# The turned residual sum of a transformer block, summed by products into PSUM in place of transposes of a finished sum

## The chip, the cores and the metric

The kernel runs on the eight cores of one Trainium2 chip, one program on all of them, each with its own rows of the sequence. The metric is the device time in microseconds of the slowest core. A core has a TensorE (matrix products into PSUM), a VectorE and a ScalarE (which read and write PSUM and SBUF), a GpSimd, a SyncE (which issues the transfers here) and 16 DMA engines.

## The reference

One block of a network on a sequence of 1024 tokens, width 1024, float32. A mixer (a state-space part, a dilated attention and a forgetting attention) gives `mixed`; what follows is what the change touches:

```python
x = x + rms_norm(mixed @ w_out[l], g_post_mix[l])      # the residual sum

h = rms_norm(x, g_pre_ffn[l])
gate, up = jnp.split(h @ w_gate_up[l], 2, axis=-1)
x = x + rms_norm((jax.nn.silu(gate) * up) @ w_down[l], g_post_ffn[l])
```

`rms_norm(x, g)` is `x * rsqrt(mean(x*x) + 1e-6) * g`. The feed-forward width is 2816.

## The kernel before

Each core computes 128 tokens of its own, so a tile of the tail is 128 tokens by 1024 columns. Every engine's program is written out by hand in order, with semaphores between the engines; nothing is planned or reordered by a tool.

The large products are each made of three float32r products of rounded parts (`three`: high times high, high times low, low times high). So each operand tile and each weight panel is split: ScalarE copies it to a rounded high part (`panels_high`, `mixed_quarter_high`), VectorE subtracts to get the low part (`panels_low`, `mixed_quarter_low`). The weights of the tail are 74 panels of 128 by 1024 floats (512 KB each): 8 of the out-projection (panels 0 to 7), then per chunk of 256 feed-forward columns four panels of gate and up and, two chunks later, two of down. Panels 8 to 11 are gate_up(0), 12 to 15 gate_up(1). SyncE issues their loads in order; the load of panel 24 and that of 25 wait for `x2_done` to reach 4, most others for a panel buffer to come free.

The stretch in question goes like this. TensorE ends the out-projection z (banks 7 and 3 of PSUM, one half of the columns each: `Z_BANK`) and runs `keep_busy(8, 5)`, eight products of the identity with itself whose result nobody reads. ScalarE makes the squares of z for the norm; VectorE multiplies z by the gain row (`gained`, into `xu`), finishes the norm's scale (`stat(ZN, 4)`), and makes the residual sum in quarters of 256 columns (`scaled_and_added`: `xu` times the scale plus the own tokens `xo`), one `x2_done` each. TensorE transposes each quarter when it is there (`mixed_turned`, two 128 by 128 tiles, banks 0, 1, 6, 7: `H2_BANK`). ScalarE copies the turned quarter, times the next norm's gain, to `h2_hi`; VectorE makes `h2_lo`. Then gate_up(0) begins, its part i with panel 8 + i and quarter i. The norm of the sum itself (`X2`) is applied later, after the gate product; ScalarE takes its squares from `xu`.

VectorE's program after the norm's scale: quarter sums 0 and 1, `gained` of the last quarter, sums 2 and 3; `h2_lo` of quarters 0 and 1; panel 9; `h2_lo` of quarters 2 and 3; panels 10 and 11; the norm's mean; panel 12; the norm's scale; panels 13 and on.

`pe.transpose` is a TensorE operation of one instruction; a plain float32 `pe.matmul` is two. `kf` is a 128 by 512 buffer of the attention stage, out of use in the tail.

Of the kernel before, what the change touches and what calls it, by code (L numbers as in the profile page):

```python
# [21 lines left out]
P = 128  # L22
D = 1024
SEQ = 1024
KT = D // P
# [19 lines left out]
CW = 256  # L45
CHUNKS = D_FF // CW
VF = ATT_W + NH
PAIRS = NH
# [21 lines left out]
for i in range(PANELS):  # L70
    if i < len(RAW_START):
        slot, last = RAW_START[i], None
    elif i in RAW_JOINS:
        slot, last = RAW_JOINS[i], None
    else:
        last = min(i_ for i_ in range(i) if i_ not in RAW_LAST)
# [36 lines left out]
SSM, DSA, FOX, ZN, X2, ON = range(len(NORMS))  # L113


def block_kernel(nc, x_t, x_own, valid, lnc_dram, gains, ffn_gains, gain_rows, w_u, w_q, w_vd, w_vf, w_k, w_panels,
                 s_par, s_bc, rows, w_glu, b_f, out_t):
    f32, f32r, bf16 = mybir.dt.float32, mybir.dt.float32r, mybir.dt.bfloat16
    ALU, ACT = mybir.AluOpType, mybir.ActivationFunctionType

    ctx = ExitStack()
    with ctx:
        cum_dram = nc.dram_tensor("cum_scratch", (NH, SEQ), f32, kind="Internal").ap()

        def sem(name):
            return ctx.enter_context(nc.semaphore(name))

        def sem_list(name, n):
# [8 lines left out]
        mix_in, tail_rows_in, last_in, out_stored = (sem(n) for n in ("mix_in", "tail_rows_in", "last_in", "out_stored"))  # L137
# [12 lines left out]
        v_mm, v_high, v_split, kw_high, kw_split, k_mm, k_evac, k_high, k_low = (sem(n) for n in (  # L150
            "v_mm", "v_high", "v_split", "kw_high", "kw_split", "k_mm", "k_evac", "k_high", "k_low"))
# [8 lines left out]
        att_scaled, mix_mm, mix_high, mix_split, z_half, x2_done, ht_mm, h2_high, h2_split = (  # L160
            sem(n) for n in ("att_scaled", "mix_mm", "mix_high", "mix_split", "z_half", "x2_done", "ht_mm", "h2_high",
                             "h2_split"))
# [2 lines left out]

        norm_sums, norm_means, norm_seeds, x2_scale = (sem(n) for n in ("norm_sums", "norm_means", "norm_seeds", "x2_scale"))
        norm_firsts = sem("norm_firsts")

        def sb(name, shape, dt=f32):
            return ctx.enter_context(nc.sbuf_tensor(name, shape, dt))  # L170

        def region(name, nbytes, *phases):

            out = {}
            for phase_no, tensors in enumerate(phases):
                with ExitStack() as phase:
                    for no, (n, shape, dt) in enumerate(tensors):
                        if n == "skip":
                            phase.enter_context(nc.sbuf_tensor(f"{name}_skip{phase_no}_{no}", [P, shape], mybir.dt.uint8))
                        else:  # L180
# [67 lines left out]
        sq, e1, e8, two, mt, hs, fz, lnc, vld, fb, mix_row, xo, xu, post_row, zo = (  # L248
            rD[n] for n in ("sq", "e1", "e8", "two", "mt", "hs", "fz", "lnc", "vld",
                            "fb", "mix_row", "xo", "xu", "post_row", "zo"))  # L250
# [5 lines left out]
        bbt, kf = rI["bbt"], rI["kf"]  # L256
# [4 lines left out]
        ident = sb("ident", [P, P])  # L261
# [14 lines left out]
        start = sb("start", [P, 2, NJ])  # L276
        st = sb("st", [P, 6, 5])
        ps = ctx.enter_context(nc.psum_tensor("ps", [P, 8, HALF], f32))
# [15 lines left out]
        Z_BANK = (7, 3)  # L294
# [51 lines left out]
        def half(h):  # L346
            return slice(h * HALF, (h + 1) * HALF)

        H2_BANK = (0, 1, 6, 7)
        MIX_BANK = (4, 5, 6)  # L350

        def quarter(c):
            return slice(c * CW, (c + 1) * CW)

        def tok(m):
            return slice(m * P, (m + 1) * P)
# [7 lines left out]
        def stat(i, n):  # L364
            return st[:, i, n:n + 1]
# [35 lines left out]
        SUMS = [*NORMS.values()]  # L401
# [490 lines left out]
        def _(dve):  # L892
            chain = [0]

            def link(ins):

                chain[0] += 1
                ins.then_inc(dve_chain, 1)
                dve.wait_ge(dve_chain, chain[0])
# [172 lines left out]
            last = slice(NC - 1, NC)  # L1072
# [47 lines left out]
            def probs_low(u):  # L1120
                for b in range(2):
                    dve.wait_ge(pt_high, 2 * u + b + 1)
                    m = seen_tiles(u, b)
                    tt(pt[:, m, 1, :], two_banks(4).rearrange("p (k n) -> p k n", n=P)[:, m], pt[:, m, 0, :].bitcast(f32),
                       ALU.subtract).then_inc(pt_low, 1)
# [61 lines left out]
            def panels_low(first, last):  # L1187

                for i in range(first, last):
                    dve.wait_ge(panel_high, i + 1)  # L1190
                    hi, lo = panel(i)
                    tt(lo, raw(i), hi.bitcast(f32), ALU.subtract).then_inc(panel_low, 1)
# [67 lines left out]
            tt(k_lo[:, 1, half(1)], kf[:], k_hi[:, 1, half(1)].bitcast(f32), ALU.subtract).then_inc(k_low, 1)  # L1260
            mixed_low(0, slice(0, 4), quarters(7))
            probs_low(9)

            row_max(10)
            head_out(8)
# [15 lines left out]
            for k in range(3):  # L1281
                cols = slice(ATT_W + k * P, ATT_W + (k + 1) * P)
# [19 lines left out]
            def gained(out, y, row_):  # L1302

                return dve.scalar_tensor_tensor(out=out, in0=y, scalar=-0.5, in1=row_, op0=ALU.mult, op1=ALU.mult)

            dve.wait_ge(tail_rows_in, 48)
            sum_of_first(ZN)
            gained(xu[:, half(0)], ps[:, Z_BANK[0], :], post_row[:, half(0)])
            sum_of_both(ZN)
            gained(xu[:, quarter(2)], ps[:, Z_BANK[1], 0:CW], post_row[:, quarter(2)])  # L1310
            norm_rstd_doubled(dve, link, ZN, stat(ZN, 0))
# [1 line left out]
            def mixed_quarter_low(c):  # L1313
                dve.wait_ge(h2_high, c + 1)
                for k in (2 * c, 2 * c + 1):
                    ins = dve.scalar_tensor_tensor(out=h2_lo[:, k, :], in0=ps[:, H2_BANK[c], tok(k % 2)],
                                                   scalar=fg_sb[:, k:k + 1], in1=h2_hi[:, k, :].bitcast(f32), op0=ALU.mult,
                                                   op1=ALU.subtract)
                ins.then_inc(h2_split, 1)

            def scaled_and_added(out, y, i, x):

                return dve.scalar_tensor_tensor(out=out, in0=y, scalar=stat(i, 4), in1=x, op0=ALU.mult, op1=ALU.add)

            for c in range(4):
                if c == 2:
                    link(gained(xu[:, quarter(3)], ps[:, Z_BANK[1], CW:], post_row[:, quarter(3)]))
                cols = quarter(c)
                scaled_and_added(xu[:, cols], xu[:, cols], ZN, xo[:, cols]).then_inc(x2_done, 1)
            mixed_quarter_low(0)  # L1330
            mixed_quarter_low(1)
            panels_low(9, 10)
            mixed_quarter_low(2)
            mixed_quarter_low(3)
            panels_low(10, 12)
            norm_mean(dve, link, X2, D, 2)
            panels_low(12, 13)
            norm_rstd(dve, link, X2)
# [169 lines left out]
        def _(pe):  # L1508
# [6 lines left out]
            def keep_busy(n, bank=7):  # L1515

                for _ in range(n):
                    pe.matmul(ps[:, bank, 0:P], ident[:], ident[:], start=True, stop=True)  # L1518
# [74 lines left out]
            for h in range(2):  # L1593
                last = pe.matmul(ps[:, 4 + h, :], ones_f[:], diag[:, 4 * h:4 * h + 4, :].rearrange("p m n -> p (m n)"),
                                 start=True, stop=True)
# [6 lines left out]
            for t in range(TS):  # L1602
                for n in range(2):
                    at = (t % 2) * SSM_W + n * P
                    last = pe.transpose(ps[0:NC, t // 2, at:at + P], ud_c[:, n, t, 0:NC], ident[:])
# [5 lines left out]
            for a in range(4):  # L1611
                for b in range(4):
                    last = pe.transpose(ps[:, a, b * P:b * P + NC], ug[0:NC, 4 * a + b].rearrange("p t c -> p (t c)"),
                                        ident[0:NC, 0:NC])
# [4 lines left out]
            for a in range(2):  # L1619
                for n in range(2):  # L1620
                    last = pe.transpose(ps[:, 7, tok(2 * a + n)], ud[:, n, WINDOW + a * P:WINDOW + (a + 1) * P], ident[:])
# [22 lines left out]
            for n in range(2):  # L1644
                for g in range(2):
                    pairs = uot[:, g, 4 * n:4 * n + 4].rearrange("p j a c -> p (j a c)")
                    last = pe.transpose(ps[:, 7, tok(2 * n + g)], pairs, ident[:])
# [270 lines left out]
            for k in range(5, KT):  # L1918
                pe.wait_ge(mix_split, k - 2)
                mixed([k])  # L1920
            keep_busy(8, 5)

            def mixed_turned(c):

                pe.wait_ge(x2_done, c + 1)
                for k in (2 * c, 2 * c + 1):
                    last = pe.transpose(ps[:, H2_BANK[c], tok(k % 2)], xu[:, tok(k)], ident[:])
                last.then_inc(ht_mm, 1)

            def gate_up(j, parts=range(GATE_UP)):  # L1930
# [135 lines left out]
```

## Time and profile before

| | |
|---|---|
| time, median of 3 runs | 367.4 us (366.88 to 370.39) |
| the profiled execution, its own time | 367.12 us |
| its span, first to last instruction, slowest core (core 4) | 365.3 us |
| spans of the eight cores | 361.8 to 365.3 us |
| TensorE busy | 344.8 us, 94% of the span |
| VectorE, ScalarE, GpSimd busy | 263.4, 196.8, 102.0 us |

The page gives one execution on the slowest core. PE is TensorE's products, PEld its weight loads, DVE VectorE, ACT ScalarE, POOL GpSimd, SP SyncE and SPq its transfers. A line such as L1304 is a line of the kernel's source. Times of instructions are microseconds from the start of the span. In a timeline, a bracket tells how long the engine was idle before, and what ended that. PEclk, in the table by stretch, is the clock that TensorE was granted, 1.00 being 2.4 GHz and 0.50 being 1.2 GHz.

### The profile page before, as it was taken

To read this page: it belongs to the slowest core of one execution; us is meant where nothing else is said; L and a number is where in the kernel's file an instruction comes from. 1 tells how busy PE (TensorE), PEld (TensorE's weight loads), DVE (VectorE), ACT (ScalarE), POOL (GpSimd) and SP (SyncE) were. 2 spreads that over 40 slices of the span, in tenths; PEclk is the share of its full clock that TensorE was granted. 3 is DMA by queue.
4 is the path that set the end of the run, shared out by engine and by line. 5 is a ranking of instruction groups with operands and counts; after the bars stand their busy time and mean duration, and the time that the engine had idled before them with its cause. 6 is when DMAs were issued, how large, how long until landed. Compare 5 with 4: busy or idle time off the path is not lost.

```text
span 365.3 us, 5066 instructions; the slowest of 8 cores (361.8 to 365.3 us)
## 1 busy us (share of the span) xinstructions
PE 344.8 (94%) x1890; PEld 298.0 (82%) x1890; DVE 263.4 (72%) x370; ACT 196.8 (54%) x322; POOL 102.0 (28%) x110
## 2 busy tenths in 40 slices
PE   6999999999969999989999999888999999999993
PEld 6878899998859989768999987765778888888882
DVE  5699996799998367653411255798999877777763
ACT  6679666020143753735111244979886777766642
POOL 5899999910379101432200010000000000000000
PEclk9989999999987899999999999999988888888999
DMA  6997200008033201591000369879999999998001
GB/s 153 267 259 276 117 2 2 0 9 252 33 112 85 92 0 39 169 313 61 2 0 0 122 178 326 297 202 291 336 337 340 342 292 339 334 345 294 3 0 58
DMA packets 19133, 60.98 MB, mean 167 GB/s; under 512 B 2328, under 2 KB 4632, under 8 KB 19108
## 3 DMA queue, kind: packets, MB, share of 16 engines
q1 hardware_dynamic: 19108, 60.66, 52.2%
q8 instruction: 15, 0.25, 0.3%
q14 instruction: 10, 0.08, 0.1%
HBM read 60.10 MB, written 0.55 MB: 166 GB/s over the span
## 4 chain that ended last, share of the span: by engine, by line
PE 65%; DVE 22%; issue 4%; DMA 3%; ACT 3%; POOL 2%; DVEq 0%; SPq 0%; POOLq 0%; ACTq 0%
PE ps L1511 17%; PE ps L1512 16%; PE ps L1513 16%; PE ps L1539 6%; DVE tm L902 3%; DVE zz L1051 3%; PE ps L1518 2%; DMA fb<-cum_scratch 2%; DVE more L902 2%; DVE zz L902 2%; PE ps L1755 2%; DVE slot_lo L902 1%; PE ps L1768 1%; DMA cum_scratch<-fz 1%; DVE mt L902 1%
## 5 line engine op out<-in xcount | busy, mean ns | idle before, releaser
L1511 PE MATMUL ps<-slot_hi,op_hi 128*128 128x384 f32 (+1 forms) x120 | 41.6, 347 | 0.0
L1375 POOL TENSOR_TENSOR k_lo<-kf,k_hi 128x512 fp32r<-128x512 f32 (+2 forms) x11 | 16.4, 1486 | 87.8 <-ACT k_hi L625 87.8
L1512 PE MATMUL ps<-slot_lo,op_hi 128*128 128x384 f32 (+1 forms) x120 | 40.7, 339 | 0.0
L1513 PE MATMUL ps<-slot_hi,op_lo 128*128 128x384 f32 (+1 forms) x120 | 40.6, 339 | 0.0
L1511 PE MATMUL ps<-op_hi,kw_hi 128*128 128x512 f32 (+2 forms) x96 | 37.1, 387 | 3.6 <-POOL kw_lo L1375 2.7
L1512 PE MATMUL ps<-op_lo,kw_hi 128*128 128x512 f32 (+2 forms) x96 | 35.8, 373 | 0.0
L1513 PE MATMUL ps<-op_hi,kw_lo 128*128 128x512 f32 (+2 forms) x96 | 35.6, 371 | 0.0
L1003 DVE SCALAR_TENSOR_TENSOR vs<-ps,rn,vs 128x384 fp32r<-128x384 f32 x14 | 8.6, 615 | 24.2 <-ACT vs L601 24.0
L902 DVE TENSOR_TENSOR split_a<-panel_raw,split_a 128x1024 fp32r<-128x1024 f32 x21 | 24.9, 1218 | 1.0 <-ACT split_a L731 1.0
L625 ACT ACTIVATE k_hi<-kf 128x512 fp32r<-128x512 f32 (+2 forms) x12 | 6.7, 562 | 33.6 <-DVE kf L902 33.5
L1511 PEld LDWEIGHTS ps<-op_hi,kw_hi 128*128 128x128 f32 x96 | 19.4, 202 | 6.4 <-POOL kw_lo L1375 2.9
L902 DVE TENSOR_TENSOR pt<-ps,pt 128x512 fp32r<-128x512 f32 (+1 forms) x24 | 14.3, 620 | 13.6 <-ACT pt L692 13.4
L1375 POOL TENSOR_TENSOR e<-e,more 128x8 f32<-128x8 f32 (+6 forms) x20 | 23.5, 1197 | 0.8
L1511 PEld LDWEIGHTS ps<-slot_hi,op_hi 128*128 128x128 f32 x120 | 22.6, 188 | 1.1 <-DVE slot_lo L902 0.8
L1512 PEld LDWEIGHTS ps<-slot_lo,op_hi 128*128 128x128 f32 x120 | 22.7, 189 | 0.0
L1513 PEld LDWEIGHTS ps<-slot_hi,op_lo 128*128 128x128 f32 x120 | 22.6, 188 | 0.0
L601 ACT ACTIVATE vs<-ps,rn 128x384 fp32r<-128x384 f32 x14 | 8.1, 580 | 26.7 <-PE ps L1513 26.7
L731 ACT ACTIVATE split_a<-panel_raw 128x1024 fp32r<-128x1024 f32 x21 | 21.4, 1057 | 0.0
L1513 PEld LDWEIGHTS ps<-op_hi,kw_lo 128*128 128x128 f32 x96 | 19.2, 200 | 2.6
L1512 PEld LDWEIGHTS ps<-op_lo,kw_hi 128*128 128x128 f32 x96 | 19.4, 202 | 2.1
L875 ACT ACTIVATE hid_hi_t<-ps 128x256 fp32r<-128x256 f32 x11 | 4.2, 385 | 30.5 <-PE ps L1950 30.5
L683 ACT ACTIVATE pr<-ps,nm 128x704 f32<-128x704 f32 (+1 forms) x12 | 11.8, 982 | 13.9 <-DVE nm L1118 13.9
(342 smaller groups left out, 973.8 us busy)
## 6 DMA issues: line engine op xcount, KB each, us to landing
panel_raw<-w_panels SPq DMA_DIRECT2D x30, 512.0 KB, 9.2
more<-w_panels SPq DMA_DIRECT2D x14, 512.0 KB, 12.0
raw_d<-w_panels SPq DMA_DIRECT2D x14, 512.0 KB, 11.9
raw_m<-w_panels SPq DMA_DIRECT2D x7, 512.0 KB, 11.7
xt<-x_t SPq DMA_DIRECT2D x6, 512.0 KB, 9.7
kw_raw<-w_k SPq DMA_DIRECT2D x6, 512.0 KB, 4.4
fb<-cum_scratch SPq DMA_DIRECT2D x6, 512.0 KB, 6.3
raw_h<-w_panels SPq DMA_DIRECT2D x5, 512.0 KB, 10.5
```

The source lines that it names most:

```text
L601: act.activation(vs[:, m, :, 0:DH], ps[:, bank, 0:ATT_W].rearrange("p (h d) -> p h d", d=DH), ACT.Copy, scale=rn[:, m:m + 1]).then_inc(v_h ...
L683: act.activation(pr[:, cols], two_banks(SCORE_BANK[u])[:, at], ACT.Exp, scale=-1.0, bias=nm[:, u:u + 1], accum_out=den[:, u:u + 1]).then_i ...
L731: act.activation(panel(i)[0], raw(i), ACT.Copy).then_inc(panel_high, 1)
L902: return dve.tensor_tensor(out, a, b, op)
L1003: dve.scalar_tensor_tensor(out=vs[:, m, :, DH:2 * DH], in0=ps[:, bank, 0:ATT_W].rearrange("p (h d) -> p h d", d=DH), scalar=rn[:, m:m + 1] ...
L1051: return dve.tensor_tensor_scan(out=row, data0=decay[:].rearrange("p j c -> p (j c)"), data1=row, initial=0.0, op0=ALU.mult, op1=ALU.add)
L1375: return pool.tensor_tensor(out, a, b, op)
L1511: pe.matmul(out, w_hi, x_hi, start=first, stop=False)
L1512: pe.matmul(out, w_hi, x_lo, start=False, stop=False)
L1513: return pe.matmul(out, w_lo, x_hi, start=False, stop=last)
L1518: pe.matmul(ps[:, bank, 0:P], ident[:], ident[:], start=True, stop=True)
L1539: ins = pe.matmul(ps[:, 2 * n + h, :], w[:, k, tok(n)], x[:, k, half(h)], start=first, stop=last)
```

## The change

The transposed residual sum is no longer a transpose. Since it is the own tokens turned plus (gained z, not yet scaled) turned and scaled per token, it is summed in PSUM: `xo` tile as the stationary operand times the identity, and the `xu` tile times a diagonal matrix that holds the norm's scale. Both are plain float32 products. The first, for the even tile of a bank, is 256 wide, over the identity and 128 columns of zeros, which clears the bank's second half. Own-token products k = 0 to 5 are issued before `keep_busy`, 6 and 7 after it, as bank 7 still holds z. VectorE builds the diagonal in `kf` from the identity, and earlier, after `probs_low(9)`, puts the identity and the zeros beside it. The residual sum itself, needed for the norm and the end, is made afterwards in two halves. In VectorE's program the four `mixed_quarter_low` now come first, then these two halves, then panels 9, 10 and 11.

```diff
@@ VectorE, in the attention stage
             probs_low(9)
+            dve.wait_ge(k_low, 2 * PAIRS)
+            dve.tensor_copy(kf[:, P:2 * P], ident[:])
+            dve.memset(kf[:, 2 * P:3 * P], 0.0).then_inc(beside_set, 1)
 
             row_max(10)
@@ VectorE, after the out-projection
-            gained(xu[:, half(0)], ps[:, Z_BANK[0], :], post_row[:, half(0)])
+            gained(xu[:, half(0)], ps[:, Z_BANK[0], :], post_row[:, half(0)]).then_inc(gained_parts, 1)
...
+            dve.tensor_scalar(kf[:, 0:P], ident[:], stat(ZN, 4), None, ALU.mult).then_inc(scale_diag, 1)
+            gained(xu[:, quarter(3)], ps[:, Z_BANK[1], CW:], post_row[:, quarter(3)]).then_inc(gained_parts, 1)
             for c in range(4):
-                if c == 2:
-                    link(gained(xu[:, quarter(3)], ps[:, Z_BANK[1], CW:], post_row[:, quarter(3)]))
-                cols = quarter(c)
-                scaled_and_added(xu[:, cols], xu[:, cols], ZN, xo[:, cols]).then_inc(x2_done, 1)
-            mixed_quarter_low(0)
-            mixed_quarter_low(1)
-            panels_low(9, 10)
-            mixed_quarter_low(2)
-            mixed_quarter_low(3)
-            panels_low(10, 12)
+                mixed_quarter_low(c)
+            dve.wait_ge(ht_mm, 4)
+            for h in range(2):
+                scaled_and_added(xu[:, half(h)], xu[:, half(h)], ZN, xo[:, half(h)]).then_inc(x2_done, 2)
+            panels_low(9, 12)
@@ TensorE, after the out-projection
-            keep_busy(8, 5)
+            pe.wait_ge(tail_rows_in, 48)
+            pe.wait_ge(beside_set, 1)
+            for k in range(KT):
+                if k == 6:
+                    keep_busy(8, 5)
+                    pe.wait_ge(gained_parts, 1)
+                    pe.wait_ge(norm_sums, SUMS[ZN] + 1)
+                if k % 2 == 0:
+                    pe.matmul(ps[:, H2_BANK[k // 2], 0:2 * P], xo[:, tok(k)], kf[:, P:3 * P], start=True, stop=False)
+                else:
+                    pe.matmul(ps[:, H2_BANK[k // 2], tok(1)], xo[:, tok(k)], ident[:], start=False, stop=False)
 
             def mixed_turned(c):
 
-                pe.wait_ge(x2_done, c + 1)
+                pe.wait_ge(scale_diag, 1)
+                if c == 3:
+                    pe.wait_ge(gained_parts, 2)
                 for k in (2 * c, 2 * c + 1):
-                    last = pe.transpose(ps[:, H2_BANK[c], tok(k % 2)], xu[:, tok(k)], ident[:])
+                    last = pe.matmul(ps[:, H2_BANK[c], tok(k % 2)], xu[:, tok(k)], kf[:, 0:P], start=False, stop=k % 2 == 1)
                 last.then_inc(ht_mm, 1)
```

## Rows read from the trace of the kernel before

**Rows 1.** The page's head: span, then busy time, share and instructions by engine.

```profile
span 365.3 us, 5066 instructions; the slowest of 8 cores (361.8 to 365.3 us)
...
PE 344.8 (94%) x1890; PEld 298.0 (82%) x1890; DVE 263.4 (72%) x370; ACT 196.8 (54%) x322; POOL 102.0 (28%) x110
```

**Rows 2.** Waits of TensorE from 254 us on: total us, times, longest.

```profile
PE ps L1511 <- DVE split_c L902: 0.5, 1, 0.5
```

**Rows 3.** Busy time by stretch, core 4: length; PE, PEld, DVE, ACT, POOL; PEclk, DMA share, GB/s.

```profile
250.00:255.00 5.00, 3.33 (x18) 2.13 (x18) 4.83 (x15) 4.24 (x14) 0.00 (x0) 1.00 0.99 280
255.00:260.00 5.00, 4.39 (x18) 3.02 (x17) 4.96 (x10) 3.69 (x9) 0.00 (x0) 1.00 1.03 362
260.00:265.00 5.00, 5.00 (x21) 3.86 (x21) 4.79 (x8) 4.99 (x6) 0.00 (x0) 0.92 0.99 317
...
335.00:340.00 5.00, 5.00 (x21) 4.17 (x20) 5.00 (x7) 3.98 (x5) 0.00 (x0) 0.81 0.32 129
340.00:345.00 5.00, 5.00 (x23) 4.11 (x22) 3.00 (x5) 2.74 (x4) 0.00 (x0) 0.92 0.02 5
```

**Rows 4.** Timeline of TensorE, core 4: start, length, engine, line, operation, tiles, count.

```profile
248.71 1.95 PE L1518 MATMUL ps<-ident 128*128 128x128 f32 x16
...
251.82 0.83 PE L1927 MATMUL ps<-ident,xu 128*128 128x128 f32 x4 [1.17 <-DVE xu L1323]
...
253.99 0.50 PE L1511 MATMUL ps<-split_k,h_hi 128*128 128x512 f32 x1
...
257.90 0.47 PE L1511 MATMUL ps<-split_c,h_hi 128*128 128x512 f32 x1 [0.53 <-DVE split_c L902]
...
262.22 0.50 PE L1511 MATMUL ps<-split_c,h_hi 128*128 128x512 f32 x1
```

**Rows 5.** Timeline of VectorE and ScalarE, core 4, same columns.

```profile
251.29 0.88 DVE L1323 SCALAR_TENSOR_TENSOR xu<-xu,st,xo 128x256 f32<-128x256 f32 x2
...
252.30 2.39 ACT L844 ACTIVATE h_hi<-ps,fg_sb 128x128 fp32r<-128x128 f32 x8 [0.59 <-PE ps L1927]
...
253.33 1.12 DVE L1316 SCALAR_TENSOR_TENSOR h_lo<-ps,fg_sb,h_hi 128x128 fp32r<-128x128 f32 x4
...
254.37 1.22 DVE L902 TENSOR_TENSOR split_k<-more,split_k 128x1024 fp32r<-128x1024 f32 x1
...
257.67 1.22 DVE L902 TENSOR_TENSOR split_c<-raw_d,split_c 128x1024 fp32r<-128x1024 f32 x1
...
260.94 1.23 DVE L902 TENSOR_TENSOR split_c<-panel_raw,split_c 128x1024 fp32r<-128x1024 f32 x1
...
262.08 3.49 DVE L902 TENSOR_TENSOR split_a<-panel_raw,split_a 128x1024 fp32r<-128x1024 f32 x3
```

**Rows 6.** Prices: timeline (TensorE) of two products, then a line's group (mean ns).

```profile
128.15 1.02 PE L1832 MATMUL ps<-wg,gt 128*128 128x256 f32 x4
129.01 0.33 PE L1779 MATMUL ps<-ident,ot 128*128 128x64 f32 x2
...
L1323 DVE SCALAR_TENSOR_TENSOR zo<-zo,st,xu 128x512 f32<-128x512 f32 x2 | 1.4, 748 | 0.0
```

**Rows 7.** Stretches of cores 0, 4 and 6 (core 6: PE alone), then core 6's timeline.

```profile
245.00:262.00 17.00, 15.35 (x69) 11.79 (x68) 15.04 (x33) 14.82 (x30) 0.00 (x0) 0.90 1.01 322
...
245.00:262.00 17.00, 14.73 (x70) 10.70 (x68) 15.03 (x32) 14.84 (x31) 0.00 (x0) 1.00 1.00 310
...
253.00:254.00 1.00, 1.00 (x5) 0.60 1.01 344
...
256.00:257.00 1.00, 1.00 (x4) 0.69 1.08 352
...
257.94 0.39 PE L1511 MATMUL ps<-split_c,h_hi 128*128 128x512 f32 x1
```

**Rows 8.** VectorE's timeline at `row_max(10)`, core 4.

```profile
226.49 1.23 DVE L1118 CUSTOM_DVE_ANT_0 ps<-ps,fb 128x1024 f32<-128x1024 f32 x1 [0.25 <-PE ps L1719]
```

**Rows 9.** The page's transfers: tile, queue, count, KB each, median us from issue to landing.

```profile
raw_m<-w_panels SPq DMA_DIRECT2D x7, 512.0 KB, 11.7
```

More of the change, by code:

```diff
@@ L167, in block_kernel @@
         norm_firsts = sem("norm_firsts")
+        gained_parts, scale_diag, beside_set = sem("gained_parts"), sem("scale_diag"), sem("beside_set")
         def sb(name, shape, dt=f32):
```

## The prediction

> **What bounds the kernel now.** I read the page first, then the waits of the TensorE from 254 us on, then the busy time by stretch, and last the timeline of the 20 us around the edit. TensorE is busy for 94% of the span, VectorE for 72% [rows 1]. From 254 us to the end TensorE waits for another engine once, 0.5 us for a VectorE split [rows 2]; in stretches such as 260 to 265 and 335 to 345 us it is busy all the time [rows 3]. So whatever comes late at 262.2 us, where that wait ends, is late at the end too. Before that point it is another engine that sets the pace: VectorE is busy 4.83 of 5.00 us from 250 to 255 and 4.96 of 5.00 from 255 to 260, TensorE only 3.33 and 4.39 [rows 3]. The edit lies there.
>
> The order of that stretch, on the slowest core: the out-projection has its last matmul streamed at 248.71, where the eight filler products of `keep_busy` begin and take 1.95 us; the transposes start at 251.82, one wait for VectorE before them; gate_up(0) starts at 253.99, its third panel at 257.90 after a wait for a split, the second panel of gate_up(1) at 262.22 after another [rows 4]. VectorE meanwhile scales and adds (251.29), makes the low halves `h2_lo` (253.33, four at a time), and **between two quarter pairs** already splits panel 9 (254.37 to 255.59); panel 11 is done at 258.89 and panel 13 at 262.17 [rows 5]. Panel 13 ready at 262.17 and TensorE starting on it at 262.22 is the wait that ends last.
>
> **The change, part by part.** The sum starts from the profiled execution: span 365.3 us, time 367.12 us (1.8 us around the span); the median of the three runs is 367.4, so the two stand 0.3 us apart.
>
> *What TensorE gains.* A plain float32 product is two instructions. Eight fillers of 128 columns are 16 instructions in 1.95 us, 0.244 us a product [rows 4]; the 256-column float32 product of the gate projection starts at 128.15 and what follows it starts at 129.01, so two products cost 0.86 us, 0.43 each [rows 6]. These are the shapes that the edit adds, so I use both prices as they stand. Own tokens k = 0 to 5 are three of each: 3 x 0.43 + 3 x 0.244 = 2.02 us, from 248.71 to 250.73. Then the fillers, which the edit puts behind them: 1.95, to 252.68. Then k = 6 and 7: 0.67, to 253.35. The waits before these (`gained_parts` 1, the diagonal at about 251.5) are over by then. The eight z products cost 8 x 0.244 = 1.95, to 255.30; the first quarter is issued at 253.84. In the old order a pair of transposes starting at 251.82 let ScalarE begin at 252.30 [rows 4, 5]; four transposes span 0.83 us [rows 4], so about 0.22 us of the 0.48 is the pair's issue and 0.26 the tail. So ScalarE begins at 254.10, not 252.30: 1.8 us late.
>
> *What VectorE loses.* Four quarter sums (two take 0.88 us, [rows 5]) become two half sums; the same operation at 512 wide takes 0.748 [rows 6], some 1.45 for two against 1.76: 0.3 us less work. The diagonal adds one operation of 128 wide; a 256-wide one takes 0.44 [rows 5], so I take 0.2. VectorE's work is a tie. Its order is not. It now does all four `mixed_quarter_low` first, waits for all eight z products, makes the half sums, and only then splits panels 9, 10 and 11. ScalarE's eight `h2_hi` take 2.39 us [rows 5], 0.6 a quarter, and pace it: from 254.10 to 256.50; `h2_lo` follows each quarter and ends at 257.11 (0.56 a quarter, from four in 1.12, [rows 5]); the half sums end at 258.56. Until 254.7 VectorE has nothing to do from about 252.1 on, 2.6 us that were full before. Panels follow at 1.16 us each (three in 3.49, [rows 5]): panel 9 is done at 259.75 (was 255.59), 10 at 260.9, 11 at 262.05 (was 258.89). From panel 11 to 13, with the norm's small steps between, the old trace needs 262.17 - 258.89 = 3.28, so panel 13 comes at 265.3 (was 262.17).
>
> *What TensorE makes of it.* Panel 8 was split long before, so the first part of gate_up(0) starts at about 255.35 and ends at 256.75; a panel is six matmuls and about 1.4 us (257.90 to 262.22 holds three panels, [rows 4]). Then it waits for panel 9 until 259.85: 3.1 us of nothing. Four panels later it stands at 259.85 + 4 x 1.4 = 265.45 and finds panel 13 split. It was there at 262.22: **+3.2 us**.
>
> Bounds of this term: were the new products no dearer than the transposes they replace (four in 0.83 us, the last of them some 0.27 long: 0.14 or less apart), TensorE would be at the z products by 251.6, when the diagonal is there too, `h2_lo` would end at 255.1, and panel 11 would be split at 260.05: +1.2. The upper end is one more such gap as 0.38 us before [rows 4]: +3.6. I take +3.2, since the prices are of the same shapes.
>
> *The clock.* On seven of the eight cores the granted clock averages 0.90 from 245 to 262 us; core 4 alone has 1.00 [rows 7]. On core 6 it fell to 0.50, the 1.2 GHz level: 0.60 of a microsecond's mean at 253, 0.69 at 256, so from 253.2 to 256.6 [rows 7]. Before that TensorE had done nothing but eight transposes since the fillers (on core 4 from 250.66 to 253.99, [rows 4]). There it cost nothing: the third panel of gate_up(0) began at 257.94 on core 6 and 257.90 on core 4 [rows 4, 7], as VectorE was later still. In the changed order TensorE stands still for 3.1 us, and when it resumes VectorE is ahead of it. If the clock falls as the pause ends and stays down as long as on core 6, it is down from about 259.8 to 263.2, all of it needed: half of that, less what falls into the last of the pause, is lost, **+1.6 us**. Bounds: 0 (no fall, as on core 4) and 1.7. I take 1.6, as seven of eight cores fell in a break of 3.3 us that held transposes, and this one holds nothing.
>
> The Trainium skill (TensorE: Matmul & The Clock Gate, Part 4: PE-mode transpose) says that transposes don't count as work for the clock gate as other matmuls do. The seven cores that fell behind eight transposes agree; core 4, which did not fall behind the same eight, does not. By that rule real products in their place speak for a clock that holds on more cores, and where it holds through the pause as well the sum is 370.1, the first rival below; by the row of core 6 it is 371.7.
>
> *The later throttle.* From about 263 us core 4 runs at 0.81 (a mean of 0.92 from 260 to 265) until about 342 (0.92 from 340 to 345), some 5 us after its transfers end (a DMA share of 0.32 from 335 to 340) [rows 3]. If that stretch begins with the heavy work and ends with the transfers, it starts 3.2 us later and ends as before: 3.2 x 0.19 = 0.6 us back; if all of it shifts, 0. I take **-0.3**.
>
> *Small things.* The copy and the clearing in `kf` stand ahead of `row_max(10)`, where VectorE had 0.25 us of idle [rows 8]: two instructions of 128 wide, each under the 0.44 of a 256-wide one [rows 5], 0.35 together as I take them, so **+0.1** (bounds 0 and 0.3). The transfers for panels 24 on wait for `x2_done` 4, at 258.6 instead of just ahead of 253.33 [rows 5]. What was issued before lands about 11.7 us after issue [rows 9], so with panels issued up to 250 us the DMA engines have work to about 261, and these panels are needed more than ten panels later: 0.
>
> Sum: 367.1 + 3.2 + 1.6 - 0.3 + 0.1 = **371.7 us**.
>
> **The rivals.**
> *No fall of the clock* (core 4's behaviour everywhere): 367.1 + 3.2 - 0.3 + 0.1 = 370.1. For it: the pause is 3.1 us, and it is preceded by 8 us of real products. Against: seven cores fell. Chance 0.27.
> *The lateness is taken up later*, 367.5: VectorE outruns TensorE (1.16 against 1.4 us a panel), so it could regain its lead. Against: once TensorE is late it has no idle time left to give up [rows 2, 3]. Chance 0.08.
> *Transfers starve*: the SyncE queue stands 5 us longer at panel 24, and if the queues drain, each microsecond of emptiness goes on to the end; drained for 1.4 us it would be 373.1, and more if longer. Against it is the landing time [rows 9]. Chance 0.07.
> *Not slower, through the die's throttle*: the pause of all cores breaks up the heavy work, and the 0.81 stretch of some 79 us (263 to 342, [rows 3]) comes late or in pieces. Each microsecond out of it gives 0.19, so it must shrink by 4.9 / 0.19 = 26 us to cancel the rest and more to win; at 45 us less the time is 363.4. The Trainium skill (TensorE: Matmul & The Clock Gate, Part 1) says that a die is held at a lower clock for as long as its cores' dense matmuls last. The trace agrees in the main but not at the end: core 4 was back at 1.00 after 342, with 17 us of matmuls to go. Chance 0.06.
>
> **How the numbers follow.** The forecast has 0.52. The range goes from 369.4 (no fall, full throttle credit of 0.6, a little less on VectorE) to 373.2 (+3.6, +1.7, no credit, +0.3 and the lower end of starved transfers); it leaves out the two cases that end near or below 367.5 and the tail of starved transfers. About 1% (3.7 us: 371.1 against 367.4) is what a measurement here can tell from no change. Slower by more: 0.85 of the forecast, the starved case and a little of the case without a fall, 0.55. Faster by more than 1% needs half of the throttle rival: 0.03. The rest, 0.42, is within 1%.
>
> **What would show it.** Right: ScalarE's first `h2_hi` 5.4 us after the out-projection's last matmul (3.6 before); panel 9 split after the half sums; a TensorE pause of about 3 us after the first panel of gate_up(0); the clock at 0.50 just after it on most cores. Wrong: panel 9 split before 257, products shorter than 0.24 us, or a TensorE that waits later on. The forecast falls if gate_up(0) has its second panel by 257 us.

## The result and the profile after

| | before | after |
|---|---|---|
| time, median of 15 runs each | 368.33 us | 371.27 us |
| ratio after to before | | 1.0081, 95% interval 1.0064 to 1.0097 |
| the profiled execution: its time, its span | 367.12, 365.3 us | 371.62, 369.8 us |

The change costs 0.81% of 368.3 us, **3.0 us** (2.4 to 3.6). That is a loss that the measurement tells from nothing, and by the 1% bound of the prediction it is "within 1%". A ratio here compares only executions in which neither die was held back; a median is over all executions.

First the page of after: its head, busy time by engine, and the transfers' row that answers to [rows 9].

```profile
span 369.8 us, 5119 instructions; the slowest of 8 cores (366.0 to 369.8 us)
...
PE 347.4 (94%) x1914; PEld 301.4 (82%) x1914; DVE 261.9 (71%) x371; ACT 196.9 (53%) x322; POOL 102.4 (28%) x110
...
raw_m<-w_panels SPq DMA_DIRECT2D x7, 512.0 KB, 13.0
```

TensorE has 24 instructions more than in [rows 1], VectorE 1.5 us less work, and the span is longer: time was lost in waiting, not in work. Next the timeline of after on core 4, all engines: start, length, engine, line, operation, tiles, count, and in brackets the idle time before and what ended it. It answers to [rows 4, 5]; the first three rows, from VectorE's attention stage, answer to [rows 8].

```profile
225.64 0.22 DVE L1265 COPY kf<-ident 128x128 f32<-128x128 f32 x1
225.83 0.17 DVE L1266 MEMSET kf<- 128x128 f32 x1
225.98 1.23 DVE L1119 CUSTOM_DVE_ANT_0 ps<-ps,fb 128x1024 f32<-128x1024 f32 x1
...
248.24 0.59 PE L1930 MATMUL ps<-kf,xo 128*128 128x256 f32 x2
...
250.21 1.95 PE L1519 MATMUL ps<-ident 128*128 128x128 f32 x16
...
251.21 0.42 DVE L1308 SCALAR_TENSOR_TENSOR xu<-ps,post_row 128x256 f32<-128x256 f32 x1
...
252.65 1.95 PE L1940 MATMUL ps<-kf,xu 128*128 128x128 f32 x16
...
253.29 2.17 ACT L845 ACTIVATE h_hi<-ps,fg_sb 128x128 fp32r<-128x128 f32 x8 [2.09 <-PE ps L1940]
...
253.95 2.16 DVE L1320 SCALAR_TENSOR_TENSOR h_lo<-ps,fg_sb,h_hi 128x128 fp32r<-128x128 f32 x8 [2.32 <-ACT h_hi L845]
...
254.62 0.50 PE L1512 MATMUL ps<-split_k,h_hi 128*128 128x512 f32 x1
...
256.03 1.41 DVE L1327 SCALAR_TENSOR_TENSOR xu<-xu,st,xo 128x512 f32<-128x512 f32 x2
...
257.35 1.22 DVE L903 TENSOR_TENSOR split_k<-more,split_k 128x1024 fp32r<-128x1024 f32 x1
...
258.72 0.47 PE L1512 MATMUL ps<-split_k,h_hi 128*128 128x512 f32 x1 [2.44 <-DVE split_k L903]
```

From 248.24 to 254.62 TensorE is never idle: own products, fillers, own products 6 and 7, z products. But ScalarE gets its first turned quarter at 253.29, 5.06 us after the out-projection's end at about 248.23, where before it was 3.6 us after. So VectorE, done at 251.63, stands still for 2.32 us in front of `h2_lo`, with panel 9 behind it in its program. The half sums come next, and panel 9 is ready at 258.57. TensorE has then waited 2.44 us.

How that travels is best seen in starts counted from each core's own out-projection end, as the cores start it at different times. Each row is worked out from TensorE's timeline; "panel 13" is the second panel of gate_up(1), which TensorE starts at 262.22 in [rows 4].

| us after the out-projection | before | after, cores 1, 5, 6, 7 | after, cores 0, 2, 3, 4 |
|---|---|---|---|
| gate_up(0) starts | 5.25 to 5.29 | 6.37 to 6.38 | 6.37 to 6.39 |
| its second panel (9) | 7.0 to 8.0 | 10.47 to 10.48 | 10.47 to 10.49 |
| panel 13 | 13.51 to 13.86 | 16.04 to 16.09 | 17.41 to 17.66 |
| end of the span, against the same core before | | +2.4 to +2.7 | +3.3 to +3.8 |

The mean of the last row over the eight cores is +3.06 us, close to the 3.0 of the ratio. (The two profiled spans differ by 4.5, as core 3 here happened to end its out-projection 2.6 us after core 4 of before.) What parts the two groups of cores is the clock. Busy time by stretch, after: length; PE, PEld, DVE, ACT, POOL; PEclk, DMA share, GB/s. The first five rows are core 4's, in the stretches of [rows 3]; then core 4 again in shorter stretches, then core 5.

```profile
250.00:255.00 5.00, 4.98 (x41) 4.69 (x40) 2.57 (x12) 2.88 (x10) 0.00 (x0) 1.00 1.04 290
255.00:260.00 5.00, 2.56 (x10) 1.77 (x9) 5.00 (x10) 3.81 (x8) 0.00 (x0) 0.93 0.47 161
260.00:265.00 5.00, 5.00 (x18) 4.01 (x17) 4.75 (x9) 3.81 (x6) 0.00 (x0) 0.73 1.03 304
335.00:340.00 5.00, 5.00 (x22) 4.15 (x21) 3.40 (x4) 4.34 (x6) 0.00 (x0) 0.81 0.87 315
340.00:345.00 5.00, 5.00 (x23) 4.11 (x21) 4.31 (x5) 2.08 (x3) 0.00 (x0) 0.85 0.02 8
...
258.00:260.00 2.00, 1.28 (x4) 1.06 (x5) 2.00 (x3) 1.29 (x3) 0.00 (x0) 0.83 0.27 49
260.00:262.00 2.00, 2.00 (x6) 1.60 (x5) 1.97 (x4) 0.82 (x3) 0.00 (x0) 0.50 1.00 338
262.00:264.00 2.00, 2.00 (x8) 1.60 (x8) 1.79 (x5) 1.99 (x3) 0.00 (x0) 0.81 1.02 291
...
258.00:260.00 2.00, 2.00 (x11) 1.60 (x10) 1.97 (x5) 0.23 (x2) 0.00 (x0) 1.00 0.84 311
260.00:262.00 2.00, 2.00 (x11) 1.65 (x10) 1.78 (x5) 1.97 (x3) 0.00 (x0) 1.00 0.93 322
262.00:264.00 2.00, 2.00 (x10) 1.61 (x9) 2.00 (x3) 2.00 (x3) 0.00 (x0) 1.00 0.98 244
```

VectorE, at 4.83 of 5.00 us from 250 to 255 in [rows 3], is busy 2.57 there, and full behind it. Core 4's clock is at 0.50, the 1.2 GHz level, from 260 to 262; core 5, after the same pause, keeps 1.00. TensorE's only wait for another engine from 250 us to the end on the slowest core (core 3), beside the 0.5 of [rows 2]:

```profile
PE ps L1512 <- DVE split_k L903: 2.4, 1, 2.4
```

### The profile page after: what moved, and what is told of

It reads as the page before. It is cut to its first block, busy times and chain, and to the rows that moved or that the text cites. A ratio compares the mean times of both kernels' runs of the same rounds, so it can differ in the third digit from the quotient of the medians.

```text
span 369.8 us, 5119 instructions; the slowest of 8 cores (366.0 to 369.8 us)
## 1 busy us (share of the span) xinstructions
PE 347.4 (94%) x1914; PEld 301.4 (82%) x1914; DVE 261.9 (71%) x371; ACT 196.9 (53%) x322; POOL 102.4 (28%) x110
## 4 chain that ended last, share of the span: by engine, by line
PE 69%; DVE 18%; issue 3%; DMA 3%; ACT 3%; POOL 1%; SPq 1%; DVEq 0%; ACTq 0%
PE ps L1512 18%; PE ps L1513 17%; PE ps L1514 17%; PE ps L1540 5%; DMA xt<-x_t 3%; DVE tm L903 3%; DVE zz L1052 2%; PE ps L1756 2%; DVE zz L903 2%; DVE slot_lo L903 1%; PE ps L1769 1%; DVE split_a L903 1%; POOL kw_lo L1376 1%; PE ps L1715 1%; DVE kf L903 1%
## 5 line engine op out<-in xcount | busy, mean ns | idle before, releaser
L1376 POOL TENSOR_TENSOR e<-e,more 128x8 f32<-128x8 f32 (+6 forms) x20 | 22.5, 1145 | 0.8
L1512 PE MATMUL ps<-split_a,h_hi 128*128 128x512 f32 x44 | 18.9, 430 | 0.0
```

The lines of the kernel that those rows point to most:

```text
L1376: return pool.tensor_tensor(out, a, b, op)
L1512: pe.matmul(out, w_hi, x_hi, start=first, stop=False)
```

## The experiments

The theory: the loss is VectorE's idle time ahead of `h2_lo`, passed on through panel 9; a fall of the clock comes on top. The rivals: the new order of VectorE's program costs by itself; it is the longer TensorE work; it is the clock alone; or it is the later stretch at 0.81. Twelve runs on three chips, four on each, against the kernel before on the same chip.

### VectorE's order alone

The kernel before, with the order of the changed kernel:

```diff
-            mixed_quarter_low(0)
-            mixed_quarter_low(1)
-            panels_low(9, 10)
-            mixed_quarter_low(2)
-            mixed_quarter_low(3)
-            panels_low(10, 12)
+            for c in range(4):
+                mixed_quarter_low(c)
+            panels_low(9, 12)
```

> The kernel before with one part of the change alone: VectorE makes all four mixed_quarter_low first and then splits panels 9, 10 and 11; the transposes and the quarter sums stay. My theory: the changed kernel loses its time because VectorE stands idle until the late products come and has put nothing into that gap; the order by itself only moves panel 9 behind one more pair of low halves, so the second panel of gate_up(0) starts about 8.2 us after the end of the out-projection (7.0 to 8.0 before), the second panel of gate_up(1) at 13.7 to 13.9 us (13.5 to 13.9 before), and the time is that of before, +0.0 to +0.4 us. Rival, the order is what costs: it shows most of the change's +3.0 us by itself, +2 us or more, with a TensorE pause of 2 us or more ahead of panel 9.

On the first chip panel 9 came at 8.02 to 8.05 us after the out-projection and panel 13 at 13.60 to 14.19, as expected, but the times (371.7 us against 370.1) gave no usable ratio. So it was run again on the third.

> The first experiment again (the kernel before, with VectorE's order of the change alone), on one chip with the three runs beside it, as its comparison lay open. Theory: the order alone puts panel 13 at 13.5 to 13.9 us after the out-projection, and the ratio to before is 0.999 to 1.002. Rival, the order is the loss: 1.005 or more.

There the ratio is **1.0000** (0.9973 to 1.0027). VectorE and TensorE on core 4 of that second run:

```profile
252.87 2.15 DVE L1316 SCALAR_TENSOR_TENSOR h_lo<-ps,fg_sb,h_hi 128x128 fp32r<-128x128 f32 x8
...
254.94 1.22 DVE L902 TENSOR_TENSOR split_k<-more,split_k 128x1024 fp32r<-128x1024 f32 x1
...
256.30 0.71 PE L1508 MATMUL ps<-split_k,h_hi 128*128 128x512 f32 x1
```

No bracket: VectorE has quarter sums to make until the transposes come, and the order leaves it no gap. Panel 9 begins 8.03 to 8.05 us after the out-projection and panel 13 at 13.58 to 13.94, as before. On five of the eight cores TensorE waits 1.1 us for panel 9 here and still has panel 13 at 13.58 to 13.63, so this pause costs nothing. The order is free as long as VectorE has no wait in it.

### The fillers

The changed kernel without `keep_busy(8, 5)`:

```diff
                 if k == 6:
-                    keep_busy(8, 5)
                     pe.wait_ge(gained_parts, 1)
```

> The changed kernel without the eight filler products (1.95 us) that stand between own-token products 5 and 6. My theory, that the lateness of the turned tiles on TensorE goes straight into VectorE's idle time and so into the end: the z products then wait for the diagonal, start about 3.1 us after the out-projection (4.4 now), so everything behind is 1.2 to 1.3 us earlier: panel 13 at 14.8 us after the out-projection where the clock holds (16.05 now), time 1.0 to 1.5 us under the changed kernel, ratio to before near 1.005. Rival, the products' lateness is hidden and only VectorE's order counts: time as in the changed kernel, 1.008. Rival, the clock: without fillers it falls on all cores and takes 1.5 us back: 1.008 or more, with 0.50 ahead of gate_up(0).

1.0064 (1.0038 to 1.009): still slower. Core 4, two rows of the timeline, then two by stretch:

```profile
251.45 2.16 DVE L1320 SCALAR_TENSOR_TENSOR h_lo<-ps,fg_sb,h_hi 128x128 fp32r<-128x128 f32 x8 [1.13 <-ACT h_hi L845]
...
256.21 0.76 PE L1512 MATMUL ps<-split_k,h_hi 128*128 128x512 f32 x1 [2.44 <-DVE split_k L903]
```

```profile
254.00:258.00 4.00, 1.79 (x4) 1.49 (x5) 4.00 (x5) 2.39 (x5) 0.00 (x0) 0.72 0.88 277
258.00:262.00 4.00, 4.00 (x16) 3.24 (x15) 3.75 (x9) 3.31 (x5) 0.00 (x0) 0.85 1.01 389
```

VectorE's gap shrinks from 2.32 to 1.13 us, and panel 9 starts at 9.30 instead of 10.48: the 1.95 us of fillers hold up the path by 1.2, as the diagonal isn't there any earlier. TensorE's pause stays at 2.44, since its own start moves with VectorE's, and the clock fell on six of eight cores. On the other two panel 13 came at 14.85 and 14.90, 1.2 us earlier than in the changed kernel. So the length of TensorE's work is about half of the lateness, and not the whole cause.

### Panels into the gap

The changed kernel; two of the three splits go where VectorE waits:

```diff
+            panels_low(9, 11)
             for c in range(4):
                 mixed_quarter_low(c)
 ...
-            panels_low(9, 12)
+            panels_low(11, 12)
```

> The changed kernel with the low halves of panels 9 and 10 made in the 2.3 us in which VectorE waits for the first turned quarter; panel 11 stays behind the half sums. My theory: the idle time is the loss, so filling it gives the loss back. Panel 9 starts right behind panel 8 at 7.8 us after the out-projection (10.48 in the changed kernel), panel 13 at 13.9 us (16.05 to 17.6), TensorE's pause of 2.4 us is gone, and with it the fall of the clock behind it: ratio to before 0.998 to 1.002, some 3 us under the changed kernel. Rival, the products on TensorE are the loss (they end 1.1 us later than the transposes did): the time stays 1 us or more above before, 1.003 to 1.005.

The starts came as expected (panel 13 at 13.65 to 13.67 us on all cores), the time did not: 360.2 us against 370.1, **0.9741** (0.9686 to 0.9795), ten microseconds where three were to be had. The rest lies in the tail. Core 0, busy by stretch, in this run, and after it the same stretch in the run of the order alone on the same chip:

```profile
330.00:335.00 5.00, 5.00 (x24) 4.05 (x23) 4.73 (x6) 3.11 (x5) 0.00 (x0) 1.00 1.02 351
```

```profile
330.00:335.00 5.00, 5.00 (x22) 4.14 (x21) 3.00 (x4) 3.30 (x5) 0.00 (x0) 0.81 0.88 313
```

With the tail at 1.00, from panel 13 to the end takes 94.7 to 95.0 us instead of about 105. The ten microseconds are the clock's: the kernel before has cores without the stretch on this chip too, and where the mean clock is 0.97 or more its cores span 356.8 us in the mean (62 spans), against 356.5 here (48). Either this schedule keeps the 0.81 away, or that comes and goes by itself. Three kinds of runs on two more chips were made for it: this version again, the same without the fillers, and TensorE's breaks bridged by work (below).

> The variant with panels 9 and 10 split in VectorE's idle time again, on a chip with the changed kernel beside it. Theory: panel 13 at 13.6 to 13.7 us on every core, so the change's loss is given back: ratio 0.998 to 1.001 to before and 2.5 to 3.5 us under the changed kernel, where the 0.81 stretch is there in both; where this chip lets the stretch go for a TensorE without a break, as in the first set, 0.97 to 0.98. Rival, that the earlier 10 us were a property of this schedule on any chip: 0.97 to 0.98 here too, with the 0.81 stretch gone from all cores while the kernel before has it.

**0.9996** (0.9971 to 1.0021), on a chip where the kernel before had most of its cores at 1.00 through the tail. VectorE, core 5:

```profile
249.84 1.22 DVE L903 TENSOR_TENSOR split_k<-more,split_k 128x1024 fp32r<-128x1024 f32 x1
250.97 1.22 DVE L903 TENSOR_TENSOR split_c<-raw_e,split_c 128x1024 fp32r<-128x1024 f32 x1
252.22 2.16 DVE L1320 SCALAR_TENSOR_TENSOR h_lo<-ps,fg_sb,h_hi 128x128 fp32r<-128x128 f32 x8
254.29 1.41 DVE L1327 SCALAR_TENSOR_TENSOR xu<-xu,st,xo 128x512 f32<-128x512 f32 x2
255.61 1.22 DVE L903 TENSOR_TENSOR split_c<-raw_d,split_c 128x1024 fp32r<-128x1024 f32 x1
```

There is no gap left, and no loss. All of the added products and fillers are still there: what cost the time was VectorE standing still.

> The fast variant (panels 9 and 10 in VectorE's idle time) without its eight fillers. The z products come 1.2 us earlier, but VectorE is then still at panel 10, so the first low half and gate_up(0) come at 6.3 us as before and panel 13 stays at 13.6 to 13.9: VectorE sets both. TensorE gets two pauses, 0.7 us ahead of the diagonal and 1.2 us ahead of gate_up(0). Theory A: with the pauses the clock falls on some cores and the 0.81 stretch returns on some pairs: time 362 to 370 us. Theory B, that the place of panels 9 and 10 is all that counts: 360 us as with the fillers.

1.0002 (0.9978 to 1.0025), panel 13 at 13.53 to 13.55. Here the 0.81 stretch was in the tail, with two panels in the gap as in the version that had none of it on the first chip. TensorE waited 1.07 us for `h2_lo`, and the clock fell on no core.

### The pause filled with products

The changed kernel, nine fillers behind the first part of gate_up(0), so that VectorE stays as late as it was:

```diff
+                    if j == 0 and i == 1:
+                        keep_busy(9, 5)
```

> The changed kernel with nine filler products (2.2 us) put into TensorE's 2.4 us pause between the first and second panel of gate_up(0), into a bank that nobody reads. Nothing is earlier on VectorE. My theory, that the pause makes the clock fall on some cores and costs them 1.5 us each: with the fillers panel 13 starts at 16.0 to 16.1 us after the out-projection on all eight cores (17.4 to 17.7 on four of them in the changed kernel), and the slowest core gains 0.3 to 1.4 us: ratio to before 1.004 to 1.007. Rival, the clock's fall costs nothing because the slowest core is one that doesn't fall: ratio 1.008 as it is.

Panel 13 stands at 16.02 to 16.08 us on all eight cores, so the clock's fall is gone. The time, 367.9 against 370.1, ratio 0.981 (0.9746 to 0.9875), again mixes in a tail at 1.00 on many cores. Cores with a mean clock of 0.97 or more span 359.0 us here (40 spans), 2.2 above the same of the kernel before. On the third chip:

> The changed kernel with nine fillers in TensorE's pause again, beside the changed kernel on one chip. Theory: panel 13 at 16.0 to 16.1 us on all cores; it gains over the changed kernel only what the fallen cores lost there, 0 to 1.4 us, and stays 2.0 to 3.0 us (1.005 to 1.008) above before where the 0.81 stretch is there in both. Rival, that the pause is the whole loss: 0.998 to 1.001, as with panels 9 and 10 moved.

**1.0058** (1.0029 to 1.0088). TensorE on core 0 there:

```profile
256.35 2.17 PE L1519 MATMUL ps<-ident 128*128 128x128 f32 x18
258.96 0.47 PE L1512 MATMUL ps<-split_k,h_hi 128*128 128x512 f32 x1 [0.44 <-DVE split_k L903]
```

No fall and no 0.81 in that profile, and still the loss: the end comes 110.6 to 110.7 us after the out-projection, against 108.2 to 108.4 with the order alone on that chip. That is 2.2 to 2.5 us, the same as panel 13's lateness. The idle time of VectorE is paid in full by itself, and the clock is not needed for it.

### The changed kernel on the other chips

> The changed kernel as it is, on the chip of the runs beside it, as their measure. In the run with panels 9 and 10 in VectorE's idle time no core ever came to the 0.81 clock that fills the tail of the other kernels, and 10 us went, where 3 were forecast. Theory A: the 0.81 stretch follows on a break of TensorE between the out-projection and gate_up (with the clock's fall and its return); the changed kernel has such a break (2.4 us ahead of panel 9), so most pairs of cores here run at 0.81 from about 265 us, ratio to before 1.003 to 1.009. Theory B: the stretch depends on the chip alone and comes and goes: then this kernel too has a good share of pairs without it, a third or more.

1.0079 (1.0048 to 1.0109), with the clock fallen on one core of eight (panel 13 at 17.67 there, 16.02 to 16.08 elsewhere). In that profile every pair of cores has the 0.81 in a part of its tail, as theory A has it; the runs below with the break bridged, on the same chip, decide against A.

> The changed kernel as it is, the measure for the three beside it: 1.006 to 1.010 to before, panel 13 at 16.0 us on the cores whose clock holds and 17.4 to 17.7 on those where it falls.

The executions scatter too widely for a ratio (364.0 to 380.2 us). In the profile the clock fell on four of the eight cores: panel 13 is at 16.03 to 16.05 on cores 2 to 5, and at 17.64 to 17.67 on cores 0, 1, 6 and 7. With the tail at 1.00 these four end, counted from their out-projection, only 0.1 to 0.8 us behind the others of their die: of the 1.6 us that the fall took, 0.8 to 1.5 came back. The waits show where part of it went. Behind panel 13, TensorE on cores 2 to 5 still waits 0.8 to 0.9 us in all for `hid`, the gated product that VectorE makes; on the four cores that fell it has no such wait.

### The break before the transposes

The kernel before with 13 fillers instead of 8, so that TensorE works until the transposes begin:

```diff
-            keep_busy(8, 5)
+            keep_busy(13, 5)
```

> The kernel before with 13 filler products in place of 8, so that TensorE works on until the first quarter sum is there (3.1 us after the out-projection); the transposes stay. VectorE's order and times stay as before: panel 13 at 13.5 to 13.9 us. Theory A (a break of TensorE ahead of gate_up brings the fall of the clock, and the 0.81 stretch with it): the clock holds at 1.00 through 250 to 258 us on more cores, fewer pairs run at 0.81, ratio to before 0.97 to 0.99. Theory A with the skill's rule on transposes (TensorE: Matmul & The Clock Gate, Part 4): as eight transposes in 2 us don't count as work, the clock falls nevertheless: ratio 0.998 to 1.002. Theory B, the chip alone: 1.000, with the share of 0.81 pairs that the kernel before has.

0.9993 (0.9967 to 1.0019). Core 0 by stretch; the eight transposes lie between 251.3 and 253.4:

```profile
252.00:254.00 2.00, 1.50 (x8) 0.89 (x7) 1.98 (x7) 1.89 (x8) 0.00 (x0) 1.00 1.07 348
254.00:256.00 2.00, 1.93 (x9) 1.25 (x8) 2.00 (x5) 1.91 (x5) 0.00 (x0) 1.00 0.97 283
...
270.00:280.00 10.00, 10.00 (x41) 8.29 (x40) 10.00 (x12) 8.12 (x10) 0.00 (x0) 0.81 0.98 339
```

The clock held on all eight cores, where it had fallen on seven in [rows 7], and on three with the order alone. It brought no time, since VectorE sets the pace there, and the 0.81 stretch stayed.

> As the run before this one, 13 fillers, and the eight transposes made as plain float32 products with the identity (0.244 us in place of 0.11 to 0.14 each). TensorE is then at work from the out-projection to the first panel of gate_up(0) but for some 0.3 us. Panel 13 is 0.1 to 0.2 us later than before at most. Theory A: no core falls to 0.50 between 250 and 258 us, and no or few pairs run at 0.81 in the tail: time 358 to 361 us, ratio 0.970 to 0.980, without any of the change's parts on VectorE. Theory B: ratio 1.000 to 1.003.

The same with plain products for the eight transposes (`pe.matmul(..., xu[:, tok(k)], ident[:], start=True, stop=True)`): 1.001 (0.9982 to 1.0039), no fall, 0.81 in the tail. So the theory that a break of TensorE brings on the 0.81 stretch, formed after the first chip, fell: without the break the stretch was still there.

## Why the prediction came near, and where it was wrong

**The number.** 371.7 us forecast, 371.27 measured. This is partly luck: the terms add up to +4.6 and the change is +3.0, while the base in the later runs was 368.3, 1.2 above the execution from which the sum started. The forecast had most of its chance on slower by over 1% (0.55); what came is the 0.42, slower by 0.8%.

**Prices of the products.** Right. The six own products forecast at 2.02 us took 1.97 (248.24 to 250.21), fillers and z products 1.95 each. Their length is only a part of what keeps ScalarE waiting: without the 1.95 us of fillers the path was 1.2 us shorter, and then the diagonal held it.

**VectorE's idle time, and panels 9 to 11 behind it.** The mechanism is right: 2.32 us of idle (2.6 forecast), the half sums, then panel 9, then a TensorE pause of 2.44 us (3.1 forecast), as the single wait of TensorE on the slowest core. It is shown by runs: the order without the idle time costs nothing (1.0000), the idle time filled with panels costs nothing (0.9996, 1.0002), the idle time without any fall of the clock costs 1.0058. One reading on the way was loose: the only wait of [rows 2] ends at 257.90, and not at 262.22, where [rows 4] has no bracket. TensorE starts there 0.05 us behind the split of panel 13, without idle time that the profile counts. The term does not hang on it.

**The size of that term** was too high: +3.2 forecast, **+2.4** measured (panel 13 at 16.06 against a mean of 13.69). Panel 9 was split 10.34 us after the out-projection and not 11.04. Two prices were off: ScalarE's first copy came at 5.06 and not 5.39, as I took 0.26 us for what a pair of products lasts after its issue; and its eight copies took 2.17 and not 2.39 us, a length read in the old order [rows 5], where the transposes come in groups with a wait between. After panel 9 the four panels took 5.58 us, as forecast (5.6).

**The clock, +1.6.** The size of one fall is right (panel 13 is 1.3 to 1.6 us later on a fallen core), its extent is wrong: it fell on four of eight cores, on one, and on four in the three profiles of the changed kernel, and I had put it on the cores that set the end in every case. Part of it also came back by the end. The reason given for it failed too: "seven of eight cores fell in a break of 3.3 us that held transposes, and this one holds nothing". Here TensorE comes to its pause from 8 us of products without idle time. What decides on which core the clock falls after such a pause was not settled.

**The rule weighed beside it.** With 13 fillers up to them, eight transposes left the clock at 1.00 on all eight cores, so the transposes by themselves do not bring the fall. The Trainium skill (TensorE: Matmul & The Clock Gate, Part 4: PE-mode transpose) says that transposes don't count as work for the clock gate as other matmuls do; whether that had a part in the fall in the kernel before is not shown. The 13 fillers also shortened the time between the last filler and gate_up(0) from 3.3 to 2.2 us, and plain products in place of the transposes were tried only with the 13.

**The later throttle, -0.3.** Wrong: nothing came back. On the four cores that held their clock the end comes 101.77 us after panel 13 on die 0 and 103.10 to 103.24 on die 1, where before it was 101.3 to 101.75 and 102.95 to 103.08. The stretch moved along with the work.

**Small things, +0.1.** `row_max(10)` starts 2.14 us after the product split ahead of it in both kernels: the copy and the clearing, 0.34 us together, lie inside the idle time of [rows 8]. So 0. The transfers did run dry, against "the DMA engines have work to about 261": the DMA share is 0.47 from 255 to 260 on core 4, where [rows 3] has 1.03, and 0.27 from 258 to 260. But no engine waits for a transfer from 262 us on, on any core. So the starving rival's condition came and its price did not: this emptiness did not go on to the end. The landing went from 11.7 to 13.0 us.

## What to carry to other kernels

When work moves to a producer that delivers later, look not at the work but at what stands in program order behind the engine that now waits; here 2.3 us of idle VectorE with three panels queued behind it made 2.4 of the 3.0 us, with the fall of the clock on top, and two independent panels put into the wait took all of it back. That made the change neutral, not a gain: no version beat the kernel before on a second chip. And set the granted clock of the whole tail beside every ratio: a version that looks 2.6% faster on one chip was level on another (0.9996).

## What the runs showed of the hardware

The 0.81 stretch is worth about 10 us of these 367 (on the first chip the cores of the kernel before span 367.2 us in the mean where the mean clock is 0.92 to 0.94, and 356.8 where it is 0.97 or more), and it is not a matter of the schedule alone: on the first chip the order-alone run had it on all cores in its profile and the version with panels in the gap on none in six runs, yet that version showed no gain on the third chip, and on the second its sister without fillers had the stretch. In many executions two cores of a die had it while the other two ran at 1.00 (mean clocks of 0.93 and 0.98 in one execution). The Trainium skill (TensorE: Matmul & The Clock Gate, Part 1) says that the whole die is taken to 13/16 and held there while the load lasts; the level agrees, the whole die does not in those executions. Why one schedule met none of it in six runs on one chip stays open.

A lateness that comes through VectorE was paid in full at the end, whether the tail ran at 0.81 (+2.4 to +2.7) or at 1.00 (+2.2 to +2.5); one that comes through TensorE's clock alone came back by half or more of its size where the tail ran at 1.00. The waits for `hid` fit that: a late TensorE uses them up, while a late VectorE moves them along. In the first profile of the changed kernel the four cores that held their clock have one such wait of 0.2 to 0.5 us, and the four that fell have none. No run was made that takes these waits away.

Finally, the fall to 0.50 after one and the same pause of 2.44 us struck one, four or six of eight cores, so its price has to be given per core and as a chance.
